# Two-layer encoder step with experts: the results of all expert steps but the last gathered and combined during the last step, the last step's rows brought to their tokens by a TensorE product

**Profile.** The page is one execution under the profiler, slowest core; times in us unless marked ns, Lnnn a source line. Parts: engine busy times, 40 slices in busy tenths (PEclk is TensorE's granted clock), DMA queues, the critical chain, the costliest instruction groups (busy, mean ns, idle before and its releaser), DMA issues.

```text
span 1311.1 us, 14251 instructions
## 1 busy us (share of the span) xinstructions
PE 1056.4 (81%) x5464; PEld 478.8 (37%) x5464; DVE 403.7 (31%) x868; ACT 229.6 (18%) x483; POOL 191.0 (15%) x347
## 2 busy tenths in 40 slices
PE   4897259999999619999997698679943999999990
PEld 0355223333333114444554344454421333333320
DVE  3635611001010164264116565322464010010105
ACT  2121100011010031112112465211120000110101
POOL 7100210000000120000011863220003000000003
PEclk9997669999999859999999799979966999999995
DMA  9999688999999945845442400856038799999966
GB/s 362 384 400 398 225 286 286 397 404 371 421 402 397 372 187 217 306 176 196 170 145 67 128 1 1 263 154 259 0 129 302 242 375 401 394 399 406 398 270 220
DMA packets 67778, 357.66 MB, mean 273 GB/s; under 512 B 9140, under 2 KB 9636, under 8 KB 35869
## 3 DMA queue, kind: packets, MB, share of 16 engines
q1 hardware_dynamic: 47232, 285.80, 56.4%
q0 software_dynamic: 18944, 70.43, 16.1%
q10 hardware_dynamic: 1532, 0.49, 0.2%
HBM read 329.22 MB, written 33.25 MB: 276 GB/s over the span
## 4 chain that ended last, share of the span: by engine, by line
PE 64%; DMA 14%; DVE 8%; POOL 4%; issue 4%; ACT 3%; SPq 2%; ACTq 0%; POOLq 0%; DVEq 0%
PE pb L943 30%; PE pb L1133 17%; DMA ring<-in_w_up_dram 5%; DMA ring<-in_ada_w_dram 3%; PE pb L852 3%; POOL ring L814 2%; SPq L467 2%; PE pb L882 2%; PE pb L1084 2%; DMA mod<-in_cache_k_dram 1%; PE pb L1232 1%; POOL xs_d L719 1%; PE pb L1289 1%; DMA h<-xs_d 1%; DMA ring<-ys_d,posi 1%
## 5 line engine op out<-in xcount | busy, mean ns | idle before, releaser
L943 PE MATMUL pb<-ring,h 128*32 128x512 f32 (+2 forms) x1312 | 299.2, 599 | 17.6 <-ACT h L1427 14.9
L1133 PE MATMUL pb<-ring,hT_raw 128*128 128x512 f32 x512 | 226.3, 598 | 1.2 <-DVE hT_raw L1725 0.8
L943 PEld LDWEIGHTS pb<-ring,h 128*32 128x32 f32 (+2 forms) x1312 | 97.9, 131 | 167.0 <-issue 146.5
L1133 PEld LDWEIGHTS pb<-ring,hT_raw 128*128 128x128 f32 x512 | 96.4, 192 | 118.1 <-issue 116.5
L943 PE MATMUL pb<-ring,stage 128*32 128x512 f32 (+2 forms) x592 | 134.7, 594 | 1.4 <-ACT stage L1440 1.4
L1926 DVE COPY hT_raw<-pb 128x512 f32<-128x512 f32 x22 | 15.2, 691 | 318.4 <-PE pb L943 318.4
L943 PE MATMUL pb<-mod,h 128*64 128x512 f32 (+2 forms) x224 | 101.3, 595 | 1.7 <-ACT h L1427 1.7
L742 POOL DMA_DIRECT2D ys_d<-hT_raw x22 | 12.1, 550 | 474.3 <-DVE hT_raw L1926 474.3
L852 PE MATMUL pb<-ring,cT 128*32 128x512 f32 x448 | 63.8, 685 | 18.4 <-DMA ring<-in_ada_w_dram 18.4
L882 PE MATMUL pb<-ident,h 128*128 128x128 f32 (+1 forms) x160 | 28.1, 327 | 53.8 <-DVE h L1720 40.7
L943 PEld LDWEIGHTS pb<-ring,stage 128*32 128x32 f32 (+2 forms) x592 | 42.1, 128 | 80.0 <-issue 78.2
(11 more groups left out here) (337 smaller groups left out, 1214.6 us busy)
## 6 DMA issues: line engine op xcount, KB each, us to landing
ring<-in_w_gate_dram SPq DMA_DIRECT2D x52, 1024.0 KB, 18.8
ring<-in_w_up_dram SPq DMA_DIRECT2D x52, 1024.0 KB, 22.6
ring<-in_w_down_dram SPq DMA_DIRECT2D x46, 1024.0 KB, 18.8
ring<-in_ada_w_dram SPq DMA_DIRECT2D x24, 1024.0 KB, 10.4
ring<-in_ada_w_dram SPq DMA_DIRECT2D x12, 2048.0 KB, 7.5
mod<-in_w_down_dram SPq DMA_DIRECT2D x14, 1024.0 KB, 27.4
ys_d<-hT_raw POOLq DMA_DIRECT2D x22, 512.0 KB, 8.0
mod<-in_w_gate_dram SPq DMA_DIRECT2D x10, 1024.0 KB, 12.1
```

Source lines behind the costliest of these rows:

```text
L943: last = T.matmul(bank[c0:c0 + c, :], lhs[:, c0:c0 + c], w[:, cols], start=start, stop=stop, tile_position=(0, c0))
L1133: last = T.matmul(bank[:, :], hT[:, k, col[t]:col[t] + P], w[:, k * 512:(k + 1) * 512], start=(k == 0), stop=(k == KC - 1))
```

**Starting point.**

| | before |
|---|---|
| median of 3 runs | 1312.88 us |
| profiled execution, its time | 1312.57 us |
| span of that execution | 1311.1 us |
| busy PE / DVE / ACT / POOL | 1056.4 / 403.7 / 229.6 / 191.0 us |
| mean DMA rate | 273 GB/s |
| step stores `ys_d<-hT_raw`, 22 | 8.0 us from issue to landing |
| last down product ends, layer 0 / layer 1 | 448.2 / 1276.9 us |

**Task.**

```python
def _moe(h, w_router, b_router, w_gate, w_up, w_down):
    ...
    # best group of experts, then the top 2 in it; weights normalised over the two
    combine = jnp.sum(jax.nn.one_hot(idx, N_EXPERTS) * wts[..., None], axis=-2)
    for e in range(N_EXPERTS):            # 16 experts, 1024 -> 512 -> 1024
        act = jax.nn.silu(h @ w_gate[e]) * (h @ w_up[e])
        term = combine[..., e:e + 1] * (act @ w_down[e])
        y = term if y is None else y + term
    return y

def _trunk(...):
    for layer in range(DEPTH):            # DEPTH = 2
        ...                               # mixer; in layer 1 shared keys and values are projected first
        x = x + g1[:, None, :] * y
        h = _modulate(x, norm_g[layer, 1], sh2, sc2)
        x = x + g2[:, None, :] * _moe(h, w_router, b_router, w_gate[layer], w_up[layer], w_down[layer])
```

**Change tried.** All steps but the last are stored and gathered as before, but the gathers are issued once step 9 (of 0 to 10) is stored and the last gate product has ended. Rows that lie in the last step or the overflow get weight zero there (`wts_e`), and their row number is set to 0. VectorE combines tiles 0 and 1, GpSimd the sample and tiles 3 and 2. The last step's rows stay on the chip, multiplied by the gate (`y_gated`) or plain for the sample (`y_plain`); a matrix `share`, built by VectorE and turned by TensorE in the steps before, holds for each token its weight for each row of the last step, and a TensorE product brings the rows to their tokens (`last_rows`, `late`). Step 9's down product moves ahead of the second half of the last gate product; the last step's weights are confined to four places of each kind, so that `yg` can lie in places of gate weights. The fill of `ys_d` at the start moves into the overflow branch. The loads of the gate row and of one norm's rows move from GpSimd's to SyncE's queue.

```diff
     for n in range(NSTEP):
         PRODUCTS += [("u", n, part) for part in range(2)]
+        if n == NSTEP - 2:
+            PRODUCTS += [("g", n + 1, 0), ("d", n, 0), ("d", n, 1), ("g", n + 1, 1)]
+            continue
...
+    LAST_HOMES = {"u": range(0, 4), "g": range(4, 8), "d": range(8, 12)}
...
-                free = [i for i in held if PLACE_STEP[q] < NSTEP - 1 or (i < 12 and (kind != "d" or i >= 4))]
+                free = [i for i in held if PLACE_STEP[q] < NSTEP - 1 or i in LAST_HOMES[kind]]
...
+    GATHER = [0, 1, TS, 3, 2]
+    POOLED = [TS, 3, 2]
+    LATE = [0, TS, 1, 2, 3]
...
# GpSimd
-            def fill_rows():
-                ...
+                for par in range(2):
+                    pool.wait_ge(y_stored[par], 16 * stores(par, b + NSTEP - 1))
+                last, at, used = SPARE_FREED[3]
+                pool.wait_ge({"g": E.gate, "u": E.up, "d": E.down}[last], 2 * (b + at) + used + 1)
+                pool.wait_ge(E.gate, 2 * (b + NSTEP))
+                for t in GATHER:
+                    for r in range(2):
+                        gather(t, r, posi[0:rows[t], 1, r, t:t + 1], LAST_ROW).then_inc(yg_loaded[t], 16)
+                pool.wait_ge(mod_loaded, (32, 112 + 32)[layer])
+                for t in POOLED:
+                    rt, st = rows[t], t // TP
+                    y0, y1 = yg[t][0:rt, 0, :], yg[t][0:rt, 1, :]
+                    pool.wait_ge(yg_scaled, NT * layer + GATHER.index(t) + 1)
+                    link(g.tensor_tensor(y0, y0, y1, ALU.add))
+                    link(g.tensor_tensor(y0, y0, mod[0:rt, 2, st, :], ALU.mult))
+                    g.tensor_tensor(x[0:rt, t, :], x[0:rt, t, :], y0, ALU.add).then_inc(pool_combined, 1)
...
# TensorE
+                    if n == NSTEP - 2:
+                        pe_gate(g + 1, (g + 1) % 2, units_of(n + 1), 1)
+                    if 3 <= n < 3 + NT:
+                        t = n - 3
+                        pe.wait_ge(share_built, 1 + NT * layer + t + 1)
+                        T.transpose(pb[7][:, 0:rows[t]], share_t[0:rows[t], t % 2, :],
+                                    ident[0:rows[t], 0:rows[t]]).then_inc(share_turned, 1)
...
+            def last_rows(layer, t, after=None):
+
+                pe.wait_ge(E.ys_act, (layer + 1) * (NSTEP + 1))
+                pe.wait_ge(E.ys_dve, (layer + 1) * (NSTEP + 1))
+                if after is not None:
+                    pe.wait_ge(combined, NCOMB * layer + 2 + LATE.index(after) + 1)
+                y = y_gated if t < TP else y_plain
+                for half in range(2):
+                    T.matmul(pb[LATE_BANKS[layer][t][half]][0:rows[t], :], share[:, col[t]:col[t] + rows[t]],
+                             y[:, 512 * half:512 * half + 512], start=True, stop=True).then_inc(y_product, 1)
...
# ScalarE, in the last step, behind the copy of the activations
+                    if g == b + NSTEP - 1:
+                        for t in GATHER:
+                            act.wait_ge(yg_loaded[t], 32 * (layer + 1))
+                            last = A.activation(yg[t][0:rows[t], 0, :], yg[t][0:rows[t], 0, :], ACT.Copy,
+                                                scale=wts_e[0:rows[t], 0, t:t + 1])
+                            if t in POOLED:
+                                last = A.activation(yg[t][0:rows[t], 1, :], yg[t][0:rows[t], 1, :], ACT.Copy,
+                                                    scale=wts_e[0:rows[t], 1, t:t + 1])
+                            last.then_inc(yg_scaled, 1)
+                        act.wait_ge(E.down, 2 * g + 2)
+                        A.activation(y_plain[:, 512:1024], pb[6][:, :], ACT.Copy).then_inc(E.ys_act, 1)
+                        act.wait_ge(E.ys_dve, g + 1 + layer)
+                        A.activation(y_plain[:, 0:512], pb[5][:, :], ACT.Copy).then_inc(E.ys_act, 1)
+                        continue
...
# VectorE, places
                 link(picked(1, selv))
+
+                link(V.tensor_scalar(poso_f, posf[:, 1, :, :], float(NSTEP * P), None, ALU.is_ge))
+                tt(wts_o, wts[:, :, :], poso_f, ALU.mult)
+                tt(poso_f, poso_f, posf[:, 1, :, :], ALU.mult)
+                link(V.tensor_copy(poso[:, :, :], poso_f))
+                link(V.tensor_scalar(poso_f, posf[:, 1, :, :], float(LAST_ROW), None, ALU.is_lt))
+                tt(wts_e, wts[:, :, :], poso_f, ALU.mult)
+                tt(poso_f, poso_f, posf[:, 1, :, :], ALU.mult)
+                link(V.tensor_copy(posi[:, 1, :, :], poso_f))
+                link(V.tensor_scalar(posf[:, 1, :, :], posf[:, 1, :, :], float(1 - LAST_ROW), None, ALU.add))
...
# VectorE, last step and behind it
+                def early(t):
+                    ...
+                    link(V.scalar_tensor_tensor(out=y0, in0=y1, scalar=wts_e[:, 1, t:t + 1], in1=y0,
+                                                op0=ALU.mult, op1=ALU.add))
+                    link(V.tensor_tensor(y0, y0, mod[:, 2, 0, :], ALU.mult))
+                    V.tensor_tensor(x[:, t, :], x[:, t, :], y0, ALU.add).then_inc(combined, 1)
...
+                    if g == b + NSTEP - 1:
+                        dve.wait_ge(mod_loaded, (112, 112 + 32)[layer])
+                        if layer == 0:
+                            scale_ready(2)
+                        early(0)
+                        dve.wait_ge(E.down, 2 * g + 2)
+                        V.tensor_tensor(y_gated[:, 0:512], pb[5][:, :], mod[:, 2, 0, 0:512],
+                                        ALU.mult).then_inc(E.ys_dve, 1)
+                        dve.wait_ge(E.ys_act, g + 1 + layer)
+                        V.tensor_tensor(y_gated[:, 512:1024], pb[6][:, :], mod[:, 2, 0, 512:1024],
+                                        ALU.mult).then_inc(E.ys_dve, 1)
+                        early(1)
+                        continue
...
+            def late(layer, t):
+
+                i, r = (0, TS, 1, 2, 3).index(t), rows[t]
+                if t in POOLED:
+                    dve.wait_ge(pool_combined, 3 * layer + POOLED.index(t) + 1)
+                for half in range(2):
+                    bank, c = pb[LATE_BANKS[layer][t][half]], slice(512 * half, 512 * half + 512)
+                    dve.wait_ge(y_product, 4 * NT * layer + 2 * i + half + 1)
+                    if t == TS:
+                        link(V.tensor_tensor(bank[0:r, :], bank[0:r, :], mod[0:r, 2, 1, c], ALU.mult))
+                    ins = V.tensor_tensor(x[0:r, t, c], bank[0:r, :], x[0:r, t, c], ALU.add)
+                ins.then_inc(combined, 1)
...
             experts(0)
+            late(0, 0)
+            late(0, TS)
+            norm_tile(2, 3, 0)
+            late(0, 1)
+            copy_transposed(1, hT, [0])
+            norm_tile(2, 3, 1)
+            late(0, 2)
+            norm_tile(2, 3, 2)
+            copy_transposed(1, hT, [1, 2])
+            late(0, 3)
```

More of the change, by code:

```diff
@@ L150, in bass_yoco_stream_step @@
     HALF_BEFORE = [before0, before1]
+    LAST_ROW = (NSTEP - 1) * P
+    GATHER = [0, 1, TS, 3, 2]
+    POOLED = [TS, 3, 2]
+    LATE = [0, TS, 1, 2, 3]
+    NCOMB = 2 + NT
+    OV_FILL = 16 * (-(-(YROWS - LAST_ROW) // SEQ))
+    LATE_BANKS = [{0: (0, 1), TS: (4, 5), 1: (6, 7), 2: (0, 1), 3: (0, 1)},
+                  {0: (0, 1), TS: (4, 5), 1: (6, 7), 2: (2, 3), 3: (0, 1)}]
     ctx = ExitStack()
@@ L186, in bass_yoco_stream_step @@
         vv = rf[:, 18432:18432 + NT * D].rearrange("p (t d) -> p t d", t=NT)
-        yg = [rf[:, c:c + 2 * D].rearrange("p (r n) -> p r n", r=2) for c in (8192, 10240, 12288, 14336, 22528)]
+        yg = [v.rearrange("p (r n) -> p r n", r=2) for v in
+              [hT_raw[:, 2304:4352]] + [rf[:, c:c + 2 * D] for c in (8192, 10240, 12288, 14336)]]
+        y_gated = hf[:, 3072:4096]
+        y_plain = hf[:, 1024:2048]
         kT = hf[:, 0:KC * TOK].rearrange("p (k t) -> p k t", k=KC)
@@ L281, in bass_yoco_stream_step @@
             + [mf[:, 2048 * i:2048 * i + 2048] for i in range(3)] + [hT_raw[:, 2304:4352]]
+        share = bandf[:, 0:TOK]
+        share_t = bandf[:, 544:800].rearrange("p (b n) -> p b n", b=2)
+        slot_no = bandf[:, 800:928]
+        share_r = bandf[:, 928:1056]
+        wts_e = t5[:, 4:6, :]
+        wts_o = t5[:, 6:8, :]
         Fs = bandf[:, 0:NF * NH].rearrange("p (t n) -> p t n", t=NF)
@@ L449, in bass_yoco_stream_step, with stores @@
         NORM_DONE = [NT * (m + 1) for m in range(5)]
+        def stores(par, g):
+            return sum(1 for i in range(par, g, 2) if i % NSTEP < NSTEP - 1)
         def turned(idx, t):
@@ L498, in _, with load_ab, load_g @@
                 unit(n)
+            def load_ab(m):
+                shift, scale, gain = STAGES[m]
+                sp.wait_ge(h_ready, NORM_DONE[m - 1])
+                for v in (shift, scale):
+                    sp.wait_ge(ada_stored[v // 2 % 2], 32 * (v // 4))
+                for v, a in ((scale, 0), (shift, 1)):
```

(93 more changed lines are left out.)

96 lines of the change are left out of this document (63 added, 33 removed).

**Outcome.** Run time went up by 0.61%.

The changed kernel takes 1320.51 us in the median of 20 runs (1312.59 to 1323.86); the kernel before took 1311.59 us in the median of its 20 runs beside them (1306.3 to 1315.73). The ratio is 1.0061, 95% interval 1.0046 to 1.0075: slower by 0.6%; the medians lie 8.9 us apart. Forecast were 1304 us, with 1295 to 1312 as the range.

A forecast was written before the change was run, and what follows sets the result against it. TensorE was taken to run almost without gaps until each layer's last down product, so the tails decide. Terms: -13 (layer 0), -1 (layer 1, GpSimd-bound), +2.4 +3 (added work, weight waits), about -9, giving 1304 us, range 1295 to 1312.

The forecast's parts named there:

- near D-11: Both layers' tails: gathers wait only for step 9's store and start about 11 us before the last down product ends.
- the first projection near D+28, 13 us saved: Layer 0's tail: after late additions, norm and transposes the first projection starts near D+28, saving 13 us of 41.
- landing and scaling were to end near D+12: Layer 0's tail: ten gathers take 13 us to issue; landing and scaling end near D+12, ScalarE's eviction queued behind.
- GpSimd is the bound, 1 us saved: Layer 1's tail: GpSimd's nine additions take 21 us from near D+6; the end comes near D+33, saving only 1 us.
- +2.4 and +3: Added costs: 2.4 us for small linked VectorE operations, about 1.2 per layer, and 3 us for waits on confined weights.
- The nine small VectorE operations: Before the positions are ready in each layer: some nine linked operations add about 1.2 us per layer on the path.
- The last steps' weights confined to four places of each kind: Last expert steps: two up halves wait for a product four or five places later, perhaps 1 to 3 us per layer.
- its strongest way to the slower side: Confined weight halves stall TensorE by some 8 us per layer while gathers compete with last loads; chance of slower 0.09.
- the prediction's 1317 us for its rival: Kernel time if confined weight halves stall TensorE some 8 us per layer and gathers compete with loads; slower given 0.09.
- Dropping the fill of `ys_d` at the start: Kernel start: dropping the fill saves nothing, as the queues were idle after it.

**Why the prediction was wrong.**

**The main cause.** The change was slower by 0.6% (1320.51 us against 1311.59) because its gain in the two tails, the stretches behind each layer's last down product, was eaten by the part of the combination that went to GpSimd, while the rest of the kernel got some 5 us longer. Two edits of order (ScalarE takes the last rows out of PSUM ahead of the late gathers, and VectorE prepares the next norm's rows later) brought the kernel to 1.0014 of the kernel before; with the same edits and GpSimd's nine operations per layer given to VectorE it was at 0.9944, at 1301.52 us, 12.6 us faster than the other of the pair (1314.15). That kernel also drops ScalarE's scaling of the second rows; but with that scaling in place and GpSimd's operations cut to 16 columns, the changed kernel ran at 0.9924 in place of 1.0061. So the idea of gathering early pays, and the split between the engines lost it. GpSimd needs 2.35 us for what VectorE does in 1.22, and while both work on the SBUF they take turns: 3.25 us for an addition of VectorE, 3.2 for one of GpSimd. The Trainium skill, page "GPSIMD Engine Reference", section "4.1 Engine selection", puts two-input operations at about twice as slow on GpSimd; the trace agrees with 2.35 against 1.22 us, 1.9 times.

**Where the gathers start: right.** They were forecast near D-11, D being the end of the last down product, and came at D-10.3 in both layers.

**Layer 0, "the first projection near D+28, 13 us saved": this step failed.** It came at D+40.4 against 41.3 before, 12.4 us later than forecast. Of these, 6.7 stand ahead of ScalarE's eviction (its copy of the last step's rows out of PSUM): landing and scaling were to end near D+12 and ended at D+18.7. The last gather took 15.65 us to land beside the projection weights (scaling began at D+16.5), and holding those loads back brought that to D+12.3. Another 4.4 stand between there and the end of the second tile that VectorE combines from gathered rows, forecast at 5 us (D+12 to D+17) and measured at 9.4: the tile's three operations took 8.3 us beside GpSimd (469.0 to 477.3) where undisturbed ones take 3.8. The last 1.3 are one norm operation beside GpSimd, 2.67 us in place of 1.28. The prediction knew both engines' durations alone and put nothing for the two together. It had the queue of ScalarE right as a wait, but moving the eviction forward alone gave only 3.3 us, because VectorE then waited for a norm's row and for GpSimd instead; with that edit, the other order edit and all tiles on VectorE the projection came at D+30.9.

**Layer 1, "GpSimd is the bound, 1 us saved": mechanism right, size off.** GpSimd started at D+4.8 and took 24.3 us for its nine operations in place of 21, three of them being slowed by VectorE; the tail was 34.9 us, against 33 forecast and 34.3 before. That GpSimd set it is shown by the kernel with its operations cut to 16 columns, where the tail was 26.5 us.

**The additions, "+2.4 and +3": partly right in sum, not in kind.** From the first projection of layer 0 to the last down product of layer 1 the changed kernel took 792.0 us against 787.3, and all its variants 790 to 793. Of these 4.7 us, 2.0 appear at once behind the first projection, where TensorE does the products for tiles 2 and 3 (1.91 us) among the projections; the prediction put no term for them. Another 1.4 us are a slower load of the first rows in layer 1 (9.43 against 8.07 us; it took 8.07 to 9.43 in the eight kernels), and 1.7 one projection (8.76 against 7.06 us) whose mean granted clock was 0.81 of full speed, 2.4 GHz, in place of 1.00, though TensorE had been busy for 7.06 of the 8 us around its start in both kernels; neither is tied to an edit. The nine small VectorE operations were forecast at 2.4 us for both layers. With them moved behind the announcement of the expert table, TensorE's wait for it fell by 4.6 us, but the time stayed at 1.0062; the chain of layer 1 puts some 0.7 us on them. These pieces add up to more than 4.7 us, so others got shorter, and how much of the 4.7 the change itself costs is open.

**The last steps' weights confined to four places of each kind: did not bite.** The prediction put 3 us on them and made them its strongest way to the slower side. The longest waits of TensorE in the expert steps show no weight load in the changed kernel, where the kernel before had 0.4 us in layer 0 and 0.6 in layer 1. From the arrival of the first rows to the last down product layer 0 took 265.7 us before and 266.2 after, layer 1 266.9 and 266.6. The slower side came by another way, to which no price had been given; that the prediction's 1317 us for its rival lies near the measured time is chance. Dropping the fill of `ys_d` at the start took 5.2 of the 6.3 MB of writes away (the other 1.0 are the last steps' results, no longer stored) and saved no time that the profile shows, as forecast.

**What stays open.** The two profiled executions differ by 5.3 us, the medians by 8.9. The stretches account for the 5.3; what makes the usual execution of the changed kernel some 3 us slower than the profiled one was not found. No run separates GpSimd's own slowness from the turns that the two engines take. The traces put layer 0's loss on the turns (4.5 us in VectorE's second tile and 1.4 in the norm, against 6.2 us won with 16 columns) and most of layer 1's on GpSimd's own durations (nine operations of 2.35 us are 21 of the 24.3).

**What to carry to other kernels.**

Before half of a chain of elementwise work goes to a second engine, price the two engines running together, not each alone: here VectorE and GpSimd on SBUF operands gave two operations in 3.29 us where VectorE alone gives 2.6. When work moves ahead of a stage's end, walk the in-order queue of every engine that also serves that end; a short eviction behind a slow gather holds everything. Undo one wait and read which comes next before counting its full length as a gain: here the eviction came 17 us earlier and the projection 3.

**What the runs showed of the hardware that was not expected.**

- Two-input operations of VectorE on 1024 columns went from 1.22 to 3.25 us beside GpSimd's, and GpSimd's from 2.34 to 3.2; operations with one input in PSUM stayed at 0.68 us for 512 columns.
- It does not help to give GpSimd fewer rows: its operations on the sample's 32 rows took the same 2.34 us as those on 128, and slowed VectorE just as much (3.25 to 3.26 us beside them, with the projection's loads held back).
- The indirect gathers of layer 0 landed after 13.5 us in the median beside the projection's weight loads (11.0 with the first of these held back), those of layer 1, with no weight loads beside them, after 6.0. In the kernel before it was 9.2 and 6.4.
